# Head norms of a hybrid decoder step: compact mean-square rows in one PSUM bank, two groups

### What is the reference?

```python
h = _rmsnorm(x, norm_g)
z = h @ w_in                      # conv value/gate, dilated q,k,v, MoBA q,k,v, three branch gates
a, b, dq, dk, dv, mq, mk, mv, gl = jnp.split(z, cuts, axis=-1)
u = a * jax.nn.sigmoid(b)
dq = _rmsnorm(dq.reshape(n, l, DIL_HEADS, DIL_HEAD_DIM), dqn)     # 12 heads of 32
dk = _rmsnorm(dk.reshape(n, l, DIL_HEADS, DIL_HEAD_DIM), dkn)
mq, mk = ...                      # the same over 4 heads of 64
# A: causal depthwise conv (31 taps) -> LayerNorm -> swish -> projection
# B: dilated window attention, 3 groups;  C: block-sparse attention over a paged cache (2048 rows, 8 samples)
# m = sum_b sigmoid(gate_b) * branch_b;  x += m @ w_out;  x += relu(RMSNorm(x) @ w_ff1)^2 @ w_ff2
```

### Which lines change?

The mean squares are written by narrow matmuls as compact rows of one PSUM bank: 32 rows for each tile, of which two tiles of the second group share a quadrant. Tiles 0 and 1 are the first group, tiles 2 to 9 the second. Each group has one root and one reciprocal; a small matmul (`spread_rms`) then spreads a tile's rows over 128 partitions into PSUM, where the product reads them. The first group's root, its two transposes' drains and the weight splits 3 to 5 of ScalarE follow unit 2 in this order; the second group's root follows unit 12. The gathers stand earlier (`KV_AT`), the transposes elsewhere (`NAT_AT`), the queries' spreads earlier (`SPREAD_AT`), and VectorE's program is reordered.

```diff
@@ -54,10 +54,17 @@
 NU = len(UNITS)
 Q_UNITS = [0, 1, 6, 7, 8]
 QK = [0, 1, 2, 3, 6, 7, 8, 9, 10, 11]
+N_MQ, N_QK = 2, 10
+
+
+def norm_place(q):
+
+    k = q if q < N_MQ else q - N_MQ
+    return (0 if q < N_MQ else 1), k % 4, k // 4
 
 
 OFF, _n = {}, 0
-for _k, _w in (("ident", P), ("eps", 1), ("sub8", 1), ("ones", P), ("bd32", P), ("bd64", P), ("blkT", P), ("blk", NB),
+for _k, _w in (("ident", P), ("eps", 1), ("sub8", 1), ("ones", P), ("sum32", 48), ("sum64", DH), ("rows_a", P), ("rows_b", P), ("blkT", P), ("blk", NB),
                ("hmask", HPG), ("mmask", 2 * MH), ("iota", NB), ("pick4", MH), ("pick16", 4 * HPG)):
     OFF[_k] = (_n, _n + _w)
     _n += _w
@@ -94,8 +101,10 @@
 
     put("ident", np.eye(P))
     put("ones", np.ones((P, P)))
-    put("bd32", (p[:, None] // DH == p[None] // DH) / DH)
-    put("bd64", (p[:, None] // ME == p[None] // ME) / ME)
+    put("sum32", (np.arange(48)[None] - 16 == p[:, None] // DH) / DH)
+    put("sum64", (np.arange(DH)[None] == p[:, None] // ME) / ME)
+    put("rows_a", p[:, None] % DH == p[None] // np.where(p < ME, ME, DH)[:, None])
+    put("rows_b", p[:, None] % DH - 16 == p[None] // DH)
     put("blkT", np.arange(NB)[:, None] == p[None] // (P // NB))
     put("blk", p[:, None] // (P // NB) == np.arange(NB)[None])
     put("hmask", p[:, None] // DH == np.arange(HPG)[None])
...
...
@@ -323,8 +333,8 @@
 
 
 
-        NAT = ([("q", U_MQ + t, 384 + P * t) for t in range(2)] + [("k", U_MK + t, 384 + P * t) for t in range(2)]
-               + [("v", U_MV + t, 384 + P * t) for t in range(2)] + [("q", U_DQ + t, P * t) for t in range(3)]
+        NAT = ([("q", U_MQ + t, 384 + P * t) for t in range(2)] + [("v", U_MV + t, 384 + P * t) for t in range(2)]
+               + [("k", U_MK + t, 384 + P * t) for t in range(2)] + [("q", U_DQ + t, P * t) for t in range(3)]
                + [("k", U_DK + t, P * t) for t in range(3)] + [("v", U_DV + t, P * t) for t in range(3)]
                + [("s", t, 0) for t in range(3)] + [("u", t, P * t) for t in range(3)])
         N_Q, N_V, N_U = 9, 15, 21
@@ -338,14 +348,15 @@
         SPREAD_BANK = [4, 5, 4, 5, 4, 7, 7, 7] + [6, 7] * 4
 
 
-        NAT_AT = {3: (0, 1), 10: (2, 3), 11: (4,), 12: (5,), 15: (6, 7), 16: (8,), 20: (9,), 21: (10,), 22: (11, 12),
-                  23: (13, 14), 24: (15, 16), 25: (17, 18), 26: (19, 20)}
-        SPREAD_AT = {4: (0, 1), 8: (2,), 12: (3,), 16: (4,), 21: (5,), 27: (6,), 31: (7,), 33: (8, 9),
+        RMS_AT = {2: (0, 1), 13: (2, 3), 14: (4, 5), 15: (6, 7), 16: (8, 9)}
+        NAT_AT = {2: (0, 1), 10: (2, 3), 15: (4, 5), 16: (6, 7), 17: (8, 9), 18: (10, 11), 19: (12, 13), 20: (14, 15),
+                  21: (16, 17), 25: (18, 19), 26: (20,)}
+        SPREAD_AT = {2: (0, 1), 5: (2,), 8: (3,), 11: (4,), 18: (5,), 27: (6,), 31: (7,), 33: (8, 9),
                      34: (10, 11, 12, 13, 14, 15)}
         SCORES_AT, TURN_AT, VALUES_AT = [26, 32, 41], [31, 35], [32, 36]
         CHAIN = 34
 
-        KV_AT = [8, 11, 15, 20, 24, 30, 33, 36, 39, 44, 44, 44, 44, 44, 44]
+        KV_AT = [6, 9, 11, 14, 24, 30, 33, 36, 39, 44, 44, 44, 44, 44, 44]
         s_d, s_m = DH ** -0.5, ME ** -0.5
         state = [(A[f"state_dil_k{g}"], A[f"state_dil_v{g}"], O[f"dk{g}_s"], O[f"dv{g}_s"]) for g in range(3)]
 
@@ -643,12 +654,25 @@
                 ins.then_inc(z_done, 1)
 
             def mean_square(q):
+                group, quad, half = norm_place(q)
                 pe.wait_ge(const_in, 16)
                 pe.wait_ge(sq_ready, q + 1)
+                if q == N_MQ:
+                    pe.wait_ge(qn_done, N_MQ)
+                lo = OFF["sum32"][0] + 16 * (1 - half)
+                pick = cst("sum64") if q < 4 else const[:, lo:lo + DH]
+                pe.matmul(ps[quad * DH:(quad + 1) * DH, 6, 0:T], pick, squ[:, q % 2], start=half == 0,
+                          stop=half == 1 or group == 0).then_inc(ms_done, 1)
+
+            def spread_rms(q):
+
+                group, quad, half = norm_place(q)
+                pe.wait_ge(rms_ready, group + 1)
                 if q >= 2:
-                    pe.wait_ge(std_done, q - 1)
-                bd = cst("bd64") if q < 4 else cst("bd32")
-                pe.matmul(ps[:, 6 + q % 2, 0:T], bd, squ[:, q % 2], start=True, stop=True).then_inc(ms_done, 1)
+                    pe.wait_ge(qn_done, q - 1)
+                r = slice(quad * DH, (quad + 1) * DH)
+                rows = const[r, OFF["rows_b" if half else "rows_a"][0]:OFF["rows_b" if half else "rows_a"][1]]
+                pe.matmul(ps[:, 7 - q % 2, 0:T], rows, rms[r, group], start=True, stop=True).then_inc(rms_spread, 1)
 
             def natural(i):
                 kind, u, _ = NAT[i]
@@ -874,6 +898,8 @@
                 unit(j)
                 if 1 <= j <= 4:
                     mean_square(j - 1)
+                for q in RMS_AT.get(j, ()):
+                    spread_rms(q)
                 if 7 <= j <= 12:
                     mean_square(j - 3)
                 if j == 5:
@@ -1064,11 +1090,10 @@
                 else:
                     sc.activation(gates[:, j - U_G], z, ACT.Identity, bias=par("b_gate", j - U_G)).then_inc(z_evac, 1)
 
-            def deviation(q):
-                sc.wait_ge(ms_done, q + 1)
-                if q >= 4:
-                    sc.wait_ge(qn_done, q - 3)
-                sc.activation(stdq[:, q % 4], ps[:, 6 + q % 2, 0:T], ACT.Sqrt, bias=cst("eps")).then_inc(std_done, 1)
+            def deviation(group):
+                sc.wait_ge(ms_done, N_QK if group else N_MQ)
+                rows = P if group else 2 * DH
+                sc.activation(rms[0:rows, group], ps[0:rows, 6, 0:T], ACT.Sqrt, bias=cst("eps", rows)).then_inc(std_done, 1)
 
             def natural_out(i):
                 kind, u, col = NAT[i]
@@ -1150,18 +1175,22 @@
 
             for j in range(NU):
                 take(j)
-                if j + WR < NU:
+                if j == 2:
+                    deviation(0)
+                    natural_out(0)
+                    natural_out(1)
+                    for u in range(WR):
+                        high(WR + u)
+                if j > 2 and j + WR < NU:
                     high(j + WR)
-                if 1 <= j <= 4:
-                    deviation(j - 1)
-                if 7 <= j <= 12:
-                    deviation(j - 3)
+                if j == 12:
+                    deviation(1)
                 if j == 5:
                     tables_out()
                 if 6 <= j <= 9:
                     x_out(2 * j - 12)
                     x_out(2 * j - 11)
-                for i in NAT_AT.get(j, ()):
+                for i in NAT_AT.get(j, ()) if j > 2 else ():
                     natural_out(i)
                 if j - 1 in SCORES_AT[:2]:
                     prompt_exp(SCORES_AT.index(j - 1))
@@ -1312,10 +1341,14 @@
             def norm_heads(q):
                 u = QK[q]
                 g = par("mqn" if q < 2 else "mkn" if q < 4 else "dqn" if q < 7 else "dkn")
-                v.wait_ge(std_done, q + 1)
+                v.wait_ge(rms_spread, q + 1)
                 v.wait_ge(z_evac, u + 1)
-                step(v.reciprocal(stdq[:, q % 4], stdq[:, q % 4]))
-                v.scalar_tensor_tensor(qkv[:, u], qkv[:, u], g, stdq[:, q % 4], ALU.mult, ALU.mult).then_inc(qn_done, 1)
+                v.scalar_tensor_tensor(qkv[:, u], qkv[:, u], g, ps[:, 7 - q % 2, 0:T], ALU.mult, ALU.mult).then_inc(qn_done, 1)
+
+            def invert_rms(group):
+                rows = P if group else 2 * DH
+                v.wait_ge(std_done, group + 1)
+                v.reciprocal(rms[0:rows, group], rms[0:rows, group]).then_inc(rms_ready, 1)
 
             def score_cache(n):
 
@@ -1539,16 +1572,25 @@
                     v.wait_ge(p_ready, 4 * h)
                 v.reciprocal(pinv[:, :], psum_[:, :]).then_inc(inv_ready, 1)
 
+            invert_rms(0)
             norm_heads(0)
             norm_heads(1)
-            for n, qs in enumerate(((2, 3), (4, 5, 6), (7, 8, 9), ())):
-                score_cache(n)
-                sum_heads(n)
-                for q in qs:
-                    norm_heads(q)
+            score_cache(0)
+            sum_heads(0)
+            score_cache(1)
+            sum_heads(1)
+            score_cache(2)
+            sum_heads(2)
+            score_cache(3)
+            sum_heads(3)
+            invert_rms(1)
             score_cache(4)
+            norm_heads(2)
+            norm_heads(3)
+            sum_heads(4)
+            for q in range(4, N_QK):
+                norm_heads(q)
             gate_conv()
-            sum_heads(4)
             score_cache(5)
             taps(0, 13)
             prompt_logits(0)
```

More of the change, by code:

```diff
@@ L191, in build_layer @@
         stv = sb("stv", [P, NG, NS, P], at=raw_at)
-        stdq = sb("stdq", [P, 4, T])
+        rms = sb("rms", [P, 2, T])
         scv = sb("scv", [NS * HALO // 2, 2, C], at=probT_at)
@@ L278, in build_layer @@
```

(1 more changed line is left out.)

### What did one profiled run look like?

How to read it: one execution, slowest core, us unless ns; L and a number is a source line. 1 busy time by engine, 2 the same in 40 slices (tenths; PEclk the granted TensorE clock), 3 DMA queues, 4 the chain that set the end, 5 groups by cost and what they waited for, 6 DMA issues and landing times.

```text
span 541.1 us, 9293 instructions
## 1 busy us (share of the span) xinstructions
PE 484.2 (89%) x3669; PEld 443.0 (82%) x3669; DVE 367.8 (68%) x477; ACT 233.2 (43%) x428; POOL 156.5 (29%) x85
## 2 busy tenths in 40 slices
PE   3959996979859989978966998999999999999997
PEld 1848895869759769957654788899999999999997
DVE  3146999999999774799441685797777774444440
ACT  6344564225346424404175335744544443434330
POOL 4555563756547524702110506300000000000000
PEclk9969999789898969979996899999999999999999
DMA  9983775476936846716989926598898999699900
GB/s 284 381 289 117 270 275 177 180 271 230 354 111 213 260 156 222 250 74 253 342 337 351 311 89 223 161 306 303 246 354 294 282 305 282 234 254 306 294 11 20
DMA packets 86235, 130.87 MB, mean 242 GB/s; under 512 B 2806, under 2 KB 82076, under 8 KB 83620
## 3 DMA queue, kind: packets, MB, share of 16 engines
q1 hardware_dynamic: 82669, 93.99, 54.5%
q0 software_dynamic: 2992, 35.95, 17.7%
q10 hardware_dynamic: 543, 0.51, 0.3%
HBM read 128.05 MB, written 24.74 MB: 282 GB/s over the span
## 4 chain that ended last, share of the span: by engine, by line
PE 56%; DVE 21%; DMA 9%; issue 9%; ACT 3%; POOL 1%; SPq 1%; ACTq 0%; DVEq 0%
PE ps L943 34%; DVE ca L1362 6%; DVE kv L1326 5%; DMA raw<-in_w_in 5%; DMA kv<-in_cache_v,pidx 3%; PE ps L631 3%; PE ps L632 3%; PE ps L633 3%; DVE stdq L1317 3%; PE ps L760 2%; PE ps L821 2%; PE ps L852 2%; DVE sm L1330 1%; DMA raw<-in_w_out 1%; PE ps L692 1%
## 5 line engine op out<-in xcount | busy, mean ns | idle before, releaser
L575 POOL TENSOR_TENSOR rawlo<-raw,whi 128x1024 fp32r<-128x1024 f32 x53 | 131.4, 2493 | 113.5 <-ACT whi L1029 113.4
L631 PE MATMUL ps<-acts,whi 128*128 128x264 f32 x424 | 130.9, 309 | 18.3 <-POOL rawlo L575 12.6
L632 PE MATMUL ps<-acts,whi 128*128 128x264 f32 x424 | 125.7, 297 | 0.0
L633 PE MATMUL ps<-acts,rawlo 128*128 128x264 f32 x424 | 125.2, 295 | 0.0
L631 PEld LDWEIGHTS ps<-acts,whi 128*128 128x128 f32 x424 | 85.8, 202 | 26.1 <-POOL rawlo L575 14.7
L1622 DVE TENSOR_TENSOR ws<-fraw,ws 128x1024 fp32r<-128x1024 f32 x64 | 78.1, 1221 | 40.2 <-ACT ws L1224 40.1
L943 PE MATMUL ps<-as,ws 128*128 128x264 f32 x768 | 94.7, 284 | 0.0
L943 PEld LDWEIGHTS ps<-as,ws 128*128 128x128 f32 x768 | 93.3, 188 | 0.2
L943 PE MATMUL ps<-hs,ws 128*128 128x264 f32 x768 | 93.2, 284 | 0.0
L943 PEld LDWEIGHTS ps<-hs,ws 128*128 128x128 f32 x768 | 92.9, 188 | 0.1
L632 PEld LDWEIGHTS ps<-acts,whi 128*128 128x128 f32 x424 | 85.8, 202 | 0.1
(11 more groups left out here) (226 smaller groups left out, 523.2 us busy)
## 6 DMA issues: line engine op xcount, KB each, us to landing
fraw<-in_w_ff SPq DMA_DIRECT2D x32, 1024.0 KB, 8.1
raw<-in_w_in SPq DMA_DIRECT2D x14, 1536.0 KB, 8.2
out_dk_s<-in_state_dil_k SPq DMA_DIRECT2D x8, 1023.5 KB
out_dv_s<-in_state_dil_v SPq DMA_DIRECT2D x8, 1023.5 KB
raw<-in_w_out SPq DMA_DIRECT2D x2, 1536.0 KB, 8.8
ebias<-bias_rows SPq DMA_DIRECT2D x4, 512.0 KB, 7.6
out_dk_s<-in_state_dil_k SPq DMA_DIRECT2D x8, 255.5 KB
out_dv_s<-in_state_dil_v SPq DMA_DIRECT2D x8, 255.5 KB
```

Of the source, the lines that this page charges most:

```text
L575: pool.tensor_tensor(raw_unit(u, rawlo), raw_unit(u), whi[u % WR][:, :, :].bitcast(F32), ALU.subtract).then_inc(wlo_ready, 1)
L631: pe.matmul(out, hi, acts[0][:, k], start=k == 0, stop=False)
L632: pe.matmul(out, hi, acts[1][:, k], start=False, stop=False)
L633: return pe.matmul(out, lo, acts[0][:, k], start=False, stop=k == KD - 1)
```

### What were the times without the change?

| | |
|---|---|
| time, median of 3 runs | 544.08 us (539.74 to 544.69) |
| profiled execution, span | 541.1 us |
| TensorE matmul busy | 484.2 us, 89% |
| VectorE busy | 367.8 us, 68% |
| ScalarE busy | 233.2 us, 43% |
| GpSimd busy | 156.5 us, 29% |
| VectorE in 80 to 130 us | 49.79 of 50 us |
| TensorE in 80 to 130 us | 40.15 of 50 us |

### What did the forecast say?

VectorE was taken to bound the kernel from about 44 us to the last key gather; gate product 4 us sooner, fifth sum (4.4 us) already done and shorter split waits gave 10 us: 544 - 10 = 534 us, range 526 to 543 us.

### Did it help?

Run time went down by 1.0%.

The new kernel takes 535.54 us (median of 20 runs, 530.14 to 542.1) where the kernel before takes 540.99 us in runs taken beside it. The ratio is 0.9899, with a 95% interval from 0.9865 to 0.9932: 1.0%, or 5.5 us, faster. Medians in this document are over all runs, while each ratio compares only the runs within 1.5% of the fastest one of their kernel, so the two can differ. The profiled execution spans 533.9 us, 7.2 us less than before.

The account below looks back on a forecast made before the run.

Parts of the forecast that it names:

- VectorE bounds the stretch: From about 44 us to the last key gather at 163 us, time taken from VectorE moves the whole kernel, if TensorE keeps up.
- The products from PSUM: Scaling of head tiles: ten products took 13.9 us where 4.9 would do, so up to 9 us more may go.
- the 23 us said: VectorE work removed: 14.3 us of reciprocals and up to 9 us of head-tile scaling, up to 23 us in all.
- The forecast of 10 us: Gain at the gather at 163.75 us, carried to the end because TensorE's order behind it hardly changes: 544 - 10 = 534 us.
- The gate product waits for TensorE's unit 20, the last that it reads: Gate product at 118.27 us waits for unit 20, with nothing to fill the gap; put at 114 us, 4 us sooner.
- The 5 us of loss at the start: TensorE loses some 5 us: units 3 to 5 get weights only behind the first group's root, reciprocal, spread and transposes.
- The taps start 10 to 12 us sooner, and so does the gather: From the earlier gate product, the fifth sum behind it and less waiting on splits, taps and gather at 163.75 us gain 10-12 us.
- nothing behind it changes: Behind the gather at 163.75 us TensorE's order hardly changes, so 10 us carry to the end.
- The way to a slower kernel: Late units 3 to 5 and second-group spreads lose 7 and 4 us, 5 us regained: 550 us; slower by over 1% 0.07.

### Why was the prediction right in direction and range, and too high in the gain?

**The main cause.** The change made the kernel 1.0% faster (ratio 0.9899, interval 0.9865 to 0.9932) because VectorE, which ran without a gap from 44 to 163 us and set the pace of gathers, splits and matmuls there, lost eight of ten reciprocals of 1.79 us (14.3 us) and the stalls of its head products beside GpSimd (17.1 us). Of these 31 us only 11 us reached the convolution taps, as VectorE now waits 13.92 us for TensorE's unit 20 ahead of the gate product: the first 13 taps started 11.05 us sooner (120.73 against 131.78 us). Of this 4.0 us were given back at once: the taps read both operands from SBUF, 5.7 of GpSimd's weight splits got through beside them instead of 3.9, at about 2.2 us a split, and they took 27.5 us instead of 23.5 us. The last gather of keys, which waits for the sum behind them, came 7.08 us sooner (156.67 against 163.75 us), and the profiled span was 7.2 us shorter. The timed gain is 5.5 us.

**VectorE bounds the stretch: right of the kernel before.** With eight reciprocals left out of the kernel before, in its own order, the same gather came 14.3 us sooner and the profiled span was 14.8 us shorter; the timed ratio was 0.9817 (0.9711 to 0.9923), some 10 us. In those traces VectorE's time moves the end microsecond for microsecond.

**The products from PSUM: right, but their stalls were mis-sized.** The prediction said that the ten products took 13.9 us before and that up to 9 us would go. Ten times their median of 1.393 us gives that 13.9 us; their sum is 22.0 us (2196 ns on average), one of them 6.77 us beside three splits of GpSimd:

```profile
L1318 DVE SCALAR_TENSOR_TENSOR qkv<-qkv,param,stdq 128x264 f32<-128x264 f32 x10 | 22.0, 2196 | 0.4
```

Read from PSUM each takes 0.48 to 0.49 us, so 17.1 us went, and with the reciprocals 31 us of VectorE's work instead of the 23 us said. The forecast of 10 us was not built on this term, but on when the gate product would come. The Trainium skill, SBUF — State Buffer, section Who interferes with whom, states that a VectorE instruction with two SBUF inputs contends with a GpSimd instruction that reads SBUF, and one with at most one SBUF input, outside VectorE's two-port modes, does not. The trace agrees: two products of the new kernel that stood wholly beside a split (from 95.78 us, the split from 95.56 us) took no longer than the others.

**The gate product waits for TensorE's unit 20, the last that it reads: wrong of the kernel before, right of the new one.** Before, unit 20 was drained at 113.57 us and VectorE came to the gate product at 118.27 us, from a cache product of 4.41 us. It was VectorE's own queue. In the new kernel VectorE stands 13.92 us idle until the drain at 115.02 us. The place was still forecast well (114 us, measured 115.43 us), since TensorE lost its waits for splits behind GpSimd's 9.35 us wait (9.8 us in 80 to 163 us of the kernel before, none in the new one) and gained work: eight spreads of 0.36 to 0.54 us, 1.8 us of waits for VectorE between them, and transposes of some 0.6 us a pair. The 5 us of loss at the start, from splits 3 to 5 standing behind the first group's root, were 1.1 us: unit 3 was drained at 41.11 us against 39.97 us, as its weights had not landed sooner in the kernel before either (ScalarE waited for them until 31.30 us there, and began on them at 32.89 us in the new kernel). That depends on when weights land: in the one execution where unit 2 of the new order came late, unit 3 was drained at 49.39 us. Since VectorE waits for unit 20 in the new kernel, eight reciprocals put back as dead work ahead of the gate product (14.7 us) moved the gather, counted from unit 20, by only 1.2 us: that part of the saving is idle time.

**The taps start 10 to 12 us sooner, and so does the gather: the step that failed.** The start was 11.05 us sooner, as the sum had it: the gate product came 2.8 us sooner, the fifth sum (4.4 us) was behind it already, and the gate product took 0.96 us instead of 4.84 us, as no split stood beside it. The second half of the sentence did not follow. I counted what the stalls behind GpSimd cost the products and the gate product, and left the same stalls of the taps at their old size. They meet more splits when they start sooner: 5.7 instead of 3.9, at about 2.2 us each, which is the 4.0 us. With the splits beside them cut to an eighth the 39 taps took 16.3 us, and the gather came 8.8 us sooner, counted from unit 20, than in the new kernel. So the forecast gain of 10 us was 7.1 us at the gather and 7.2 us at the end of the profiled execution; that nothing behind it changes was right. The predicted 534 us lies near the measured 535.54 us partly by luck, because the kernel before measured 540.99 us in the longer series, not the 544.08 us that the sum began with; from 540.99 us the sum gives 531 us.

**The way to a slower kernel** (late splits at the start, spreads waiting for VectorE) was the wrong one; its two costs, put at 7 us and 4 us, were 1.1 us and 1.8 us. A way to lose the gain lay in the same taps. With ten transposes moved behind unit 20 the gate product came 3.3 us sooner, the taps took 16.2 us, and the last key gather came at 163.26 us, where the kernel before has it (163.75 us). The kernel took 540.06 us, with a ratio to the kernel before of 1.0106 (1.0047 to 1.0166), while the median of that kernel over all runs beside it was 542.4 us. One split of GpSimd now stood 14.5 us among the taps, TensorE waited 8.6 us for it, and VectorE waited 18.19 us for TensorE's scores. With the spreads left out as well unit 20 was drained 9.6 us sooner than in the new kernel, the gather came at 156.80 us, no sooner than there, and the ratio was 1.0089 (1.0029 to 1.015). That the starved split is the cause is read from these traces; no run took it away with the transposes late.

**What stays open.** Which of the two engines waits in a collision was read and not steered. In the new kernel splits that began 0.2 to 1.0 us behind the one before got through among the taps in 2.3 to 2.7 us, and so did one right behind a gather's issue (123.47 us). Splits that began after a longer idle time of GpSimd (7.25 us there, 1.64 us at 123.78 us with the transposes late) had to wait until the taps ended. What decides that was not isolated. How much of the 1.0% is the products' and how much the reciprocals' was not separated either. The new order of the fifth sum alone brings nothing measurable in the kernel before (ratio 1.0005, 0.9925 to 1.0085). The change also moved the gathers and the queries' spreads to earlier units; no run put these back alone, so their part in the waits of GpSimd that are gone stays open.

### What carries over to other kernels?

Count what work taken off the bounding engine is worth at the first instruction that waits for something else, and again behind it: here 31 us of VectorE became 11 us at the start of the taps and 7 us at their end. Add up such a group from its total and not from its median: ten products with a median of 1.4 us took 22.0 us. When two engines hold each other up, moving one in time changes the length of both, so a row of such instructions can't be carried over at its old duration. Reading one operand from PSUM, as the head products do here, took those instructions out of the collision.

### What did the runs show of the hardware that was not expected?

- A VectorE row of `scalar_tensor_tensor` with its operands in SBUF and a GpSimd `tensor_tensor` beside it take turns, and the turns can be very uneven. A 128x256 tap took about 0.36 us in undisturbed stretches (11 in 4 us) and three passed in 4 us (124 to 128 us of the new kernel) beside splits. Over eight profiled executions the 39 taps grew by about 2.2 us for each split of 2.3 to 2.7 us that got through beside them, so VectorE nearly stood still meanwhile.
- The loser may lose for the whole row and not for one instruction: one 2.4 us split lasted 14.54 us beside some 33 taps (11 in each of three windows of 4 us). The Trainium skill, SBUF — State Buffer, section SBUF: two separate sides, says that whichever starts first, the VectorE instruction with two SBUF inputs or the GpSimd instruction, gets the shared port pair for the whole instruction while the other fully blocks. The traces here show waits over more than one instruction: a product of 6.77 us ended 0.3 us behind the third of three splits, and the split among the taps 2.2 us behind the last of them.
- Making TensorE faster ahead of such a row can take the whole gain away: with the transposes behind unit 20 the unit was drained 3.3 us sooner and the last key gather came 6.6 us later (163.26 against 156.67 us), with a ratio to the kernel before of 1.0106 where the new kernel has 0.9899.
